# Hybrid decoder layer on 8 cores: order of the opening loads, and who makes the positions, key numbers and tile 0

### Which function is being tuned?

```python
def reference(x, positions, g_mix_pre, w_in, ...):      # x: (1, 512, 2048) float32
    h = rms_norm(x, g_mix_pre)
    c_q, c_kv, k_r, sq, sk, sv = split(h @ w_in)        # widths 512, 512, 64, 1024, 128, 128
    q, k, v = latent up-projections of rms_norm(c_q), rms_norm(c_kv); rope(positions) on q's part and k_r
    out_a = causal attention, 8 heads                    # masked by kpos <= qpos
    out_b = sliding-window attention, 16 heads, 2 kv heads, sinks and learned relative bias
    x = x + rms_norm(concat(out_a, out_b) @ w_o, g_mix_post)
    h = rms_norm(x, g_ffn_pre)
    ff = (silu(h @ w_gate) * (h @ w_up)) @ w_down        # D_FF = 5632
    return x + rms_norm(ff, g_ffn_post)
```

### Which lines change?

The first weight tile is loaded in two parts: the columns for the rotary key and the latents by SyncE's queue, the last 256 by ACT's queue right behind the first half of x's first pair. The positions come next and the second half after them. The positions' input now holds the key numbers too. Two matmuls ahead of tile 0 spread both, the mask is made within tile 0 on VectorE, and GpSimd's diagonal, its matmul and the four columns of `small` for it go. The early multiplications of ones are 6 and not 11. In tile 0 the square of x moves from ACT to VectorE and the copy of the own tokens from ACT to GpSimd. ACT issues the later loads of x behind the split of a tile's weights and not ahead of the tile's work. Tile 0 takes bank 5 last.

```diff
@@ -98,15 +98,14 @@
 PIECES = (((0, 2), (2, 2)), ((0, 1), (1, 1), (2, 1), (3, 1)))
 PITCH = P + 8
 BETWEEN = 6
-EARLY = 11
+EARLY = 6
 
 
 G_PRE, G_POST, G_FPRE, G_FPOST = 0, KD, 2 * KD, 3 * KD
 G_KV, G_CQ = 4 * KD, 4 * KD + KL
 INV_FREQ = G_CQ + KL
 SINKS = INV_FREQ + 1
-KEY_NO = SINKS + S_PAIRS
-OWN_NO = KEY_NO + KT
+OWN_NO = SINKS + S_PAIRS
 SMALL = OWN_NO + 1
 
 
@@ -210,10 +209,9 @@
     return (core * T - WINDOW + place) % S
 
 
-def token_numbers(core):
-
-    tokens = token_order(core).astype(np.float32)
-    return np.concatenate([tokens.reshape(KT, P).T, np.tile(tokens[WINDOW:KEYS], 2)[:, None]], axis=1)
+def own_numbers(core):
+
+    return np.tile(token_order(core)[WINDOW:KEYS].astype(np.float32), 2)[:, None]
 
 
 def build(nc, x_t, gain_in_two, positions, small_in, matrices_in, buckets, rel_bias, w_first, w_stream, out):
@@ -288,9 +286,9 @@
         sq_tmp = [sb(f"sq_tmp{i}", A + 64 + 2 * i, [P, S]) for i in range(2)]
         rel_rows = sb("rel_rows", A + 68, [NUM_BUCKETS + 1, S_HEADS])
         bucket_sel = sb("bucket_sel", A + 68.5, [NUM_BUCKETS + 1, BAND])
-        band = sb("band", A + 69.5, [S_HEADS, BAND])
-        pos_i = sb("pos_i", A + 71, [1, S], I32)
-        pos_f = sb("pos_f", A + 77, [1, S])
+        band = sb("band", A + 72, [S_HEADS, BAND])
+        pos_i = sb("pos_i", A + 71, [1, 2 * S], I32)
+        pos_f = sb("pos_f", A + 75, [1, 2 * S])
         ones_row = sb("ones_row", A + 79, [1, P])
         ang, kk, kh = (sb(n, A + 73 + 2 * i, [P, S]) for i, n in enumerate(("ang", "kk", "kh")))
         mask = sb("mask", A + 70, [P, S])
@@ -313,7 +311,6 @@
         qr = sb("qr", A + 46, [P, PAIRS, 2 * T])
         k_cos, k_sin, cos_r, sin_r = (
             sb(n, A + 48 + 2 * i, [P, S]) for i, n in enumerate(("k_cos", "k_sin", "cos_r", "sin_r")))
-        key_diag = sb("key_diag", A + 54, [P, KT, P])
         diag = sb("diag", A + 48, [P, KT, P])
         sq = sb("sq", A + 52, [P, S_PAIRS, 2 * T])
         kt = sb("kt", A + 56, [P, S_GROUPS, KEYS])
@@ -357,7 +354,7 @@
         w_in = [sem(f"w_in{i}") for i in range(S_QA + 1)]
         tail_in = {(N_ALL - 2 + i, c): sem(f"tail_in{i}{c}") for i in range(2) for c, _ in PIECES[i] if c}
         gain_in = sem("gain_in")
-        x_second, w_second = sem("x_second"), sem("w_second")
+        x_second, w_second, w_third = sem("x_second"), sem("w_second"), sem("w_third")
         x_in = [sem(f"x_in{i}") for i in range(X_SEMS)]
         small_ready, matrices_ready, pos_ready, rel_ready = (
             sem(n) for n in ("small_ready", "matrices_ready", "pos_ready", "rel_ready"))
@@ -378,7 +375,7 @@
 
             "x_taken x_low own_ready x_kept x_summed ones_made spread band_made angle_made sines",
 
-            "cos_made turns_made keys_laid keys_spread mask_made own_in_turn pos_made pos_taken",
+            "cos_made turns_made keys_spread mask_made own_in_turn pos_made pos_taken",
 
             "ms_mm roots col_roots col_norm diag_made row_mm row_taken",
 
@@ -456,7 +453,7 @@
                         sync.dma_start(raw[PLACE[n]][:, columns], w_stream[stream_no(n), 0:P, columns]
                                        ).then_inc(tail_in[n, c] if c else w_in[PLACE[n]], 16)
                 elif n == 0:
-                    sync.dma_start(raw[PLACE[n]][:, 0:W1_COLS], w_first[0, :, 0:W1_COLS]).then_inc(w_in[PLACE[n]], 16)
+                    sync.dma_start(raw[PLACE[n]][:, 0:ROPE + LORA], w_first[0, :, 0:ROPE + LORA]).then_inc(w_in[PLACE[n]], 16)
                 elif n == 1:
                     sync.dma_start(raw[PLACE[n]][:, W1_COLS:2 * W1_COLS], w_first[0, :, W1_COLS:2 * W1_COLS]
                                    ).then_inc(w_second, 16)
@@ -507,6 +504,9 @@
 
             nc.gpsimd.memset(rel_rows[NUM_BUCKETS:NUM_BUCKETS + 1, :], 1.0).then_inc(E["ones_made"], 1)
             pool.wait_ge(E["ones_made"], 4)
+
+            pool.wait_ge(x_in[0], 16)
+            nc.gpsimd.tensor_copy(x_own[:, 0, :], x_raw[:, 0, WINDOW:KEYS]).then_inc(E["x_kept"], 1)
 
             for k in range(KD):
                 pool.wait_ge(E["x_low"], k + 1)
@@ -543,10 +543,6 @@
                                         mask[:, 0:WINDOW].unsqueeze(1).broadcast_to([P, 4, WINDOW]),
                                         ALU.add).then_inc(E["bias_masked"], 1)
 
-            pool.wait_ge(used, FIRST)
-            nc.gpsimd.tensor_tensor(key_diag[:, :, :], ident.unsqueeze(1).broadcast_to([P, KT, P]),
-                                    small[:, KEY_NO:KEY_NO + KT].unsqueeze(2).broadcast_to([P, KT, P]),
-                                    ALU.mult).then_inc(E["keys_laid"], 1)
             pool.wait_ge(bias_in, 32)
             pool.wait_ge(E["bias_shifted"], 2)
             pool.wait_ge(E["mask_made"], 1)
@@ -588,6 +584,8 @@
                     act.wait_ge(w_second, 16)
                 else:
                     act.wait_ge(w_in[PLACE[n]], 16 * landings(n))
+                if k == 0:
+                    act.wait_ge(w_third, 16)
                 if k >= HIS:
                     act.wait_ge(used, first_no(k - HIS) + 1)
                 copy(hi_of(k)[:, 0:ROPE], raw[PLACE[n]][:, first_cols(k, 0, ROPE)])
@@ -605,8 +603,10 @@
                 act.dma_start(x_raw[:, 2 * p:2 * p + 2, :], x_t[p]).then_inc(x_in[p % X_SEMS], 16)
 
             act.dma_start(x_raw[:, 0, :], x_t[0, :, 0, :]).then_inc(x_in[0], 16)
+            act.dma_start(raw[PLACE[0]][:, ROPE + LORA:W1_COLS], w_first[0, :, ROPE + LORA:W1_COLS]
+                          ).then_inc(w_third, 16)
+            act.dma_start(pos_i[:, :], positions).then_inc(pos_ready, 16)
             act.dma_start(x_raw[:, 1, :], x_t[0, :, 1, :]).then_inc(x_second, 16)
-            act.dma_start(pos_i[:, :], positions).then_inc(pos_ready, 16)
             for p in range(1, X_SEMS):
                 x_load(p)
 
@@ -615,15 +615,17 @@
             act.wait_ge(small_ready, 16)
             for k in range(KD):
                 x_landed(act, k)
+                hi_made = copy(x_hi[:, k, :], x_raw[:, k, :], small[:, G_PRE + k:G_PRE + k + 1])
+                if k == 0:
+                    hi_made.then_inc(E["x_taken"], 1)
+                else:
+                    copy(x_own[:, k, :], x_raw[:, k, WINDOW:KEYS])
+                    if k >= 3:
+                        act.wait_ge(E["x_summed"], k - 2)
+                    nc.scalar.activation(sq_tmp[k % 2][:, :], x_raw[:, k, :], ACT.Square).then_inc(E["x_taken"], 1)
+                split_hi(k)
                 if k % 2 == 0 and k // 2 + X_SEMS < KD // 2:
                     x_load(k // 2 + X_SEMS)
-                copy(x_hi[:, k, :], x_raw[:, k, :], small[:, G_PRE + k:G_PRE + k + 1])
-                copy(x_own[:, k, :], x_raw[:, k, WINDOW:KEYS]).then_inc(E["x_kept"], 1)
-                if k >= 3:
-                    act.wait_ge(E["x_summed"], k - 2)
-                nc.scalar.activation((sq_tmp[k % 2] if k else x_sq)[:, :], x_raw[:, k, :],
-                                     ACT.Square).then_inc(E["x_taken"], 1)
-                split_hi(k)
                 if k == 4:
 
                     act.wait_ge(E["band_made"], 1)
@@ -910,11 +912,14 @@
             dve.wait_ge(small_ready, 16)
             for k in range(KD):
                 x_landed(dve, k)
+                if k == 0:
+                    tt(x_sq[:, :], x_raw[:, 0, :], x_raw[:, 0, :], ALU.mult)
                 ts(own_x[:, k, :], x_raw[:, k, WINDOW:KEYS], small[:, G_PRE + k:G_PRE + k + 1], None,
                    ALU.mult).then_inc(E["own_gained"], 1)
                 if k == 0:
                     dve.wait_ge(pos_ready, 16)
                     nc.vector.tensor_copy(pos_f[:, :], pos_i[:, :]).then_inc(E["pos_made"], 1)
+                    dve.wait_ge(E["x_kept"], 1)
                 if k == 2:
                     dve.wait_ge(E["spread"], 1)
                     ts(ang[:, :], bank[7][:, :], small[:, INV_FREQ:INV_FREQ + 1], None,
@@ -924,6 +929,10 @@
                 stt(x_lo[:, k, :], x_raw[:, k, :], small[:, G_PRE + k:G_PRE + k + 1],
                     f(x_hi[:, k, :]), ALU.mult, ALU.subtract).then_inc(E["x_low"], 1)
                 split_lo(k)
+                if k == 0:
+                    dve.wait_ge(E["keys_spread"], 1)
+                    ts(mask[:, :], bank[6][:, :], small[:, OWN_NO:OWN_NO + 1], NEG, ALU.is_gt, ALU.mult
+                       ).then_inc(E["mask_made"], 1)
                 if k == 3:
                     dve.wait_ge(E["spread"], 2)
                     nc.vector.tensor_copy(band[:, :], bank[7][0:S_HEADS, 0:BAND]).then_inc(E["band_made"], 1)
@@ -947,10 +956,6 @@
             link(ts(q_eps, m_col[:, KT:NORMS], EPS, None, ALU.mult))
             dve.wait_ge(E["c_sq"], KT)
             stt(c_mean, c_sum, 1.0 / LORA, c_eps, ALU.mult, ALU.add).then_inc(E["col_roots"], 1)
-            dve.wait_ge(E["keys_spread"], 1)
-            dve.wait_ge(band_moved, 16)
-            ts(mask[:, :], bank[7][:, :], small[:, OWN_NO:OWN_NO + 1], NEG, ALU.is_gt, ALU.mult
-               ).then_inc(E["mask_made"], 1)
```

(25 more changed lines are left out.)

### What did one profiled run look like?

One profiled execution on the slowest core, in us unless ns is written; L12 is line 12 of the kernel. 1 busy time (PEld: TensorE's weight loads), 2 busy tenths in 40 slices (PEclk: granted clock), 3 DMA queues, 4 the chain that ended last, 5 costly groups with the idle time before them and its releaser, 6 DMA issues.

```text
span 567.8 us, 6148 instructions; the slowest of 8 cores (564.5 to 567.8 us)
## 1 busy us (share of the span) xinstructions
PE 478.7 (84%) x2602; PEld 242.4 (43%) x2602; DVE 111.0 (20%) x223; ACT 107.1 (19%) x229; POOL 60.3 (11%) x79
## 2 busy tenths in 40 slices
PE   7999999999999999999999876777767568665665
PEld 5776774364433453444443321222214335333332
DVE  3599825434320024000000000000000000000001
ACT  5465544244211221210111000000000010000000
POOL 2547821011000000000000000000000000000000
PEclk9999999999999999999999999989999999999998
DMA  8999999999999999999999999999999999999994
GB/s 231 331 335 345 309 330 327 346 341 342 346 325 339 335 336 345 345 343 338 331 345 338 336 347 336 341 337 346 338 341 343 335 334 345 325 344 351 341 334 151
DMA packets 28044, 187.76 MB, mean 331 GB/s; under 512 B 3326, under 2 KB 3503, under 8 KB 6898
## 3 DMA queue, kind: packets, MB, share of 16 engines
q1 hardware_dynamic: 26444, 182.38, 94.8%
q10 hardware_dynamic: 1574, 5.00, 2.7%
HBM read 186.83 MB, written 0.54 MB: 330 GB/s over the span
## 4 chain that ended last, share of the span: by engine, by line
DMA 46%; PE 46%; DVE 5%; ACT 2%; issue 1%; SPq 1%; POOL 0%; DVEq 0%
PE bank L418 44%; DMA raw<-w_stream 41%; DMA raw<-w_first 2%; DMA x_raw<-x_t 2%; DVE ang L874 1%; DVE low L882 1%; DVE x_lo L874 1%; ACT c_rows L582 0%; PE bank L1357 0%; PE bank L1404 0%; PE bank L1274 0%; ACT sp L706 0%; DVE stats L874 0%; DVE kk L874 0%; POOL sp L564 0%
## 5 line engine op out<-in xcount | busy, mean ns | idle before, releaser
L418 PE MATMUL bank<-raw,x_g 128*64 128x512 f32 x704 | 161.8, 603 | 32.9 <-DMA raw<-w_stream 31.7
L418 PE MATMUL bank<-raw,hid 128*64 128x256 f32 x704 | 85.8, 385 | 42.1 <-DMA raw<-w_stream 41.0
L418 PEld LDWEIGHTS bank<-raw,x_g 128*64 128x64 f32 x704 | 47.8, 137 | 137.8 <-issue 95.6
L418 PEld LDWEIGHTS bank<-raw,hid 128*64 128x64 f32 x704 | 48.7, 136 | 78.1 <-DMA raw<-w_stream 43.8
L1135 DVE TENSOR_TENSOR gu<-bank,r_ffn 128x512 f32<-128x512 f32 x11 | 7.6, 692 | 203.9 <-PE bank L418 203.9
L571 POOL TENSOR_TENSOR hid<-gu,act_h 128x256 f32<-128x256 f32 x11 | 8.0, 725 | 289.7 <-ACT act_h L820 289.7
L418 PE MATMUL bank<-high,x_hi 128*128 128x512 f32 (+1 forms) x80 | 30.6, 383 | 3.1 <-DVE x_lo L874 2.2
L418 PE MATMUL bank<-high,x_lo 128*128 128x512 f32 (+1 forms) x80 | 30.0, 375 | 0.0
L418 PE MATMUL bank<-low,x_hi 128*128 128x512 f32 (+1 forms) x80 | 29.9, 384 | 0.0
L418 PE MATMUL bank<-raw,mix 128*64 128x512 f32 x128 | 29.5, 599 | 0.5 <-ACT mix L581 0.5
L581 ACT ACTIVATE g_rows<-bank 128x512 f32<-128x512 f32 x11 | 6.6, 597 | 99.3 <-PE bank L418 99.3
(11 more groups left out here) (227 smaller groups left out, 452.4 us busy)
## 6 DMA issues: line engine op xcount, KB each, us to landing
raw<-w_stream SPq DMA_DIRECT2D x165, 1024.0 KB, 32.0
raw<-w_first SPq DMA_DIRECT2D x7, 832.0 KB, 27.9
x_raw<-x_t ACTq DMA_DIRECT2D x7, 512.0 KB, 15.3
raw<-w_stream SPq DMA_DIRECT2D x2, 512.0 KB, 32.0
raw<-w_stream SPq DMA_DIRECT2D x4, 256.0 KB, 23.2
raw<-w_first SPq DMA_DIRECT2D x2, 416.0 KB, 8.5
x_raw<-x_t ACTq DMA_DIRECT2D x2, 256.0 KB, 7.0
sp<-band_row ACTq DMA_DIRECT2D x2, 252.0 KB, 9.2
```

The lines of the kernel that those rows point to most:

```text
L418: return nc.tensor.matmul(out_, lhs, rhs, start=first, stop=last)
```

### How long did it take before?

| what | value |
|---|---|
| median of 3 runs | 571.37 us (571.16 to 571.83) |
| span of the profiled execution (slowest core) | 567.8 us (cores 564.5 to 567.8) |
| TensorE (PE) busy | 478.7 us, 84% |
| VectorE (DVE) busy | 111.0 us, 20% |
| ScalarE (ACT) busy | 107.1 us, 19% |
| GpSimd (POOL) busy | 60.3 us, 11% |
| moved by DMA | 187.76 MB, mean 331 GB/s |

### What happened to the run time?

About level: a run takes 0.25% more time than it did.

The change made the kernel slower: ratio 1.0025 to the kernel before, with a 95% interval of 1.0015 to 1.0036, which is 1.4 us of 571.5 and puts the change at 572.9 us, above the forecast's 571.0 us and its range to 572.3 us. The median of its twelve runs, 573.55 us, holds some disturbed runs; the ratio leaves them out. The profiled execution has a span of 570.1 us on its slowest core.

The account below looks back on a forecast made before the run. The weight stream was taken to bound the kernel; TensorE's gain of about 1 us, perhaps half passed on through the dips, summed to -0.4 us. Forecast 571.0 us, range 569.5 to 572.3 us.

Parts of the forecast that it names:

- The weight stream sets the end: Whole span: TensorE waits 72.7 us for weights; its or VectorE's early savings count only where transfers stood still.
- Tile 0 starts near 11 us: Opening: two spreading matmuls, some 2.2 us, wait for the cast ahead of tile 0, which started at 10.27 us before.
- The clock, 0.66 from 10 to 15 us, may stay low as long or longer: TensorE in the opening: fewer matmuls of ones precede tile 0, so the low clock may last; no size given.
- TensorE gains about 1 us: TensorE overall: gains about 1 us, of which the dips can give the stream perhaps half, for -0.4 us in sum.
- the dips: Two places behind the first stage where too few ring slots were freed: 0.12 and 0.11 of 4 us, about 0.9 us together.
- the opening's loss: First 5 us: DMA share 0.48, 2.6 us lost; claimed to stay, give or take 0.3 us for one more issue on ACT.
- The way to the slower side: Later x loads and tile 0 at lower clock free slots later; dips grow 1.5 us, to 572.9 us; slower's chance 0.17.

### Why was the prediction wrong?

The forecast was 571.0 us, a gain of 0.4 us, with a range to 572.3 us; the change cost 1.4 us, which makes 572.9 us. The main cause of the loss is TensorE's clock in the opening. The change cuts the multiplications of ones from 11 to 6, and TensorE then stood still for 2.96 us on the slowest core until the positions had been cast. The granted clock fell to 0.50 near 10 us and stayed there to about 16.5 us, so the two one-row matmuls that spread the positions and the key numbers took 3.62 us, and most of tile 0 ran at half speed. With 11 multiplications again in the changed kernel the spreading took 1.98 us, the mean clock from 8 to 18 us rose from 0.71 to 0.96, and the first stage ended at 80.19 us as a mean of the cores instead of 81.74 us; the ratio to the kernel before fell from 1.0025 (1.0015 to 1.0036) to 1.0012 (0.9999 to 1.0024). Those two intervals overlap. The sharper pair is the changed kernel with its loads undone: 1.0033 (1.0021 to 1.0046) with 6 multiplications of ones, 1.0008 (0.9999 to 1.0017) with 11. And in the kernel before, 6 in place of 11 alone gave 1.0012 (1.0003 to 1.0021), though tile 0 began no later there (9.06 us for 9.43 us). By the ratios of the two pairs the number of ones is worth half to three quarters of the loss; the rest stays open.

The weight stream shows where the time is lost. By 100 us each core had moved 32.1 MB before and 31.7 MB after; at the mean of 331 GB/s that is 1.2 us (an estimate), nearly the 1.4 us measured. With 11 multiplications in the changed kernel it was 32.2 MB. With its loads undone it was 31.4 MB with 6 and 32.1 MB with 11.

Point by point:

- "The weight stream sets the end, so TensorE's time counts only where the transfers stand still." Right in its first half. TensorE's waits for the stream went from 72.7 to 75.9 us. Idle transfers behind the first stage are only a part of the loss: from 80 to 88 us the missing DMA share grew from 0.20 to 0.49 us as a mean of the cores, and from 0.56 to 1.20 us on the slowest. Over the 64 core profiles of the eight kernels compared here, cores whose first stage ended between 78 and 80 us lost 0.09 us of DMA time from 80 to 88 us and had a mean span of 565.1 us (19 cores); between 82 and 83 us it was 0.73 us and 567.7 us (7 cores), and between 83 and 85 us 1.49 us and 569.4 us (8 cores). This is a correlation: cores also differ in when their transfers begin, and five of the last eight are of one kernel, the changed one with its loads undone. That lateness itself costs time was shown by holding TensorE up at the full clock: in the kernel before with 17 multiplications of ones, tile 0 began 1.7 us later, and the ratio was 1.0017 (1.0008 to 1.0026).
- "Tile 0 starts near 11 us." Right as a mean of the cores (11.20 us), short on the slowest, which sets the time: 13.28 us. The term behind it was mis-sized: two spreading matmuls were put at 2.2 us, from 1.12 us for one at the full clock, and took 3.62 us at the half clock. Nor did the positions come a microsecond sooner there: their cast began at 9.00 us for 9.15 us, and took 0.68 us for 0.41 us.
- "The clock, 0.66 from 10 to 15 us, may stay low as long or longer." This is the step that failed. It was named and then left out of the sum. The sum thus put the lower clock at nothing. The value was read on the slowest core before, where the clock from 8 to 18 us was 0.83; on the other seven cores it was 1.00. So the change had a full clock to lose on nearly every core, and lost it: 0.66 to 0.83 on all eight, with the first stage ending 1.4 us later. The Trainium skill, "TensorE: Matmul & The Clock Gate", section "What's actually happening", says that the throttled state is the default and activity releases it. The trace agrees in the pace of the ones: on the slowest core before their starts are 0.43 us apart up to 4.6 us and 0.21 us apart from 4.9 us on, while on the slowest core after they stay 0.43 us apart to the end. It agrees in the 0.50 behind the gap of 2.96 us too.
- "TensorE gains about 1 us, of which the dips give half." Wrong in sign where it counts. At the end of the first stage TensorE was 1.4 us later (mean of the cores). What it had saved, the key numbers' matmul and the wait around it, came behind that: from the fourth group of products of the next stage on, it was 1.1 us earlier (93.5 for 94.6 us), and the dip at 156 to 160 us closed, which gave back 0.43 us of DMA share as a mean of the cores (0.44 to 0.04 us on the slowest). On the slowest core the loss from 80 to 88 us, 0.64 us more, is larger than that gain; as a mean of the cores, 0.29 us, it is not. What outweighs the gain is the 0.4 MB that the stream was behind by 100 us; at 200 us it was behind by as much, 65.7 MB for 66.1 MB.
- "The change issues the first transfers in the same places and the opening's loss stays." Borne out: with the changed loads alone the ratio was 0.9994 (0.9985 to 1.0004).
- The way to the slower side was named: tile 0 later at the lower clock, slots freed later, dips 1.5 us deeper, 572.9 us. Its first steps are what happened, and its time was met. But that is luck in part: the dips at 80 to 88 us grew by 0.29 us as a mean of the cores and 0.64 us on the slowest, not by 1.5 us. Its other half, the later issue of x's loads, showed no cost: the changed loads alone gave 0.9994, and undoing them in the changed kernel didn't lower the ratio. With a chance of 0.17 this way was rated too low.

What stays open: with 11 multiplications the changed kernel still stood at 1.0012 (0.9999 to 1.0024), and at 1.0008 (0.9999 to 1.0017) with its loads undone as well, with the stage's end and the bytes moved by 100 us as before. Each can just be zero; both lie above 1. A part may be the clock again, which was 0.83 on two and on four of the eight cores there. Whether the moved work and the spreading ahead of tile 0 cost something beyond that was not tested by themselves. Nor is it shown how a late TensorE slows the stream where the DMA share shows no idle time.

### What carries over to other kernels?

Before shortening a warm-up, look at what the first real instruction waits for, and keep the engine busy up to there: here the clock was lost behind the gap and paid for over the next tile. Read the granted clock on every core before pricing it; here the slowest core was the one exception. Check the clock column against the pace of equal instructions. Where a stream of loads through a ring sets the end, early lateness of its consumer can cost time, as it did here; compare the bytes moved by a fixed time, since the share of busy DMA time showed only a part of it.

### What did the runs show of the hardware?

In the kernel before with 6 multiplications of ones a gap of 4.07 us ahead of tile 0 left the clock of core 1 at 0.50 from 10 to 14 us, in which TensorE was busy for 3.76 of 4 us; it was back at 1.00 from 16 us on. In the changed kernel, with its loads undone, the clock was 0.50 until 18 us on the slowest core, after a gap of 3.34 us and 3.78 us of matmuls that read a single row. The same four records of these one-row matmuls took 1.98 us when ones ran up to them or ended up to 1.15 us ahead of them. One-row matmuls were followed by a lower clock even without a gap: on core 3 of the changed kernel with its loads undone and 11 multiplications, TensorE was busy all the time from 5 us on, the one-row matmuls ran from 7.82 to 9.80 us, and the clock went from 1.00 to 0.50 between 11 and 12 us. The same edit of the number of ones lowered the clock from 8 to 18 us on some cores to 0.66 and left it at 1.00 on others (kernel before with 6: two cores at 0.66, four at 0.83, two at 1.00). The length of the gap alone doesn't tell which: in that kernel gaps of 1.60 and 1.71 us left the clock at 1.00, and in the changed kernel one of 1.24 us, with the one-row matmuls behind it, did not.
